# The last pass of a down projection, taken token piece by token piece

### What is the reference?

```python
def rms_norm(x, g):
    xf = x.astype(jnp.float32)
    y = xf * lax.rsqrt(jnp.mean(xf * xf, axis=-1, keepdims=True) + RMS_EPS)
    return (y * g.astype(jnp.float32)).astype(x.dtype)
...
    hf = rms_norm(x, norm_ffn)
    ff = jax.nn.silu(jnp.einsum('btd,df->btf', hf, w_ffn_gate)) * jnp.einsum('btd,df->btf', hf, w_ffn_up)
    return x + jnp.einsum('btf,fd->btd', ff, w_ffn_down)
...
    y_prompt = rms_norm(xp, norm_final)
    y_sample = rms_norm(xs, norm_final)
```

### Which lines change?

The passes become 39, 39 and 8 chunks. In the last pass the order of the loops is turned: the token piece is outside and the output chunk inside. Its weights for all 32 output chunks (`wk`) are loaded during the gate and up matmuls of that pass and kept. The pass before stores the residual by pieces (`xa_p`), and the last pass holds it in 16 tiles of four chunks (`xz`), the first eight used again for the third piece. When a piece is through, its sum of squares, root and reciprocal are taken, and its rows are scaled and stored among the groups of the next piece. The output is stored by pieces (`y_p`).

```diff
-PASSES = ((0, 38), (38, 38), (76, 10))
+PASSES = ((0, 39), (39, 39), (78, 8))
...
+        if ti == len(PASSES) - 1:
+            for pi, (c0, n) in enumerate(OWN):
+                for c in range(KC):
+                    put(new(), pi, "wz", c, ti, c0, n, 0, nch)
+            break
...
-    y_t = dout("y_t", [KC, 128, T])
+    y_p = [dout("y%d" % i, [8, 128, 4 * n]) for i, (_, n) in enumerate(OWN)]
...
+    scaled_at = lambda c: () if c < 4 else (c - 4,) if c < 28 else (2 * c - 32, 2 * c - 31)
...
 # TensorE
+            if g.kind == "wz":
+                if g.pi == 0 and g.a % 8 == 0:
+                    PEe.wait_ge(s_wk[g.a // 8], 128)
+                slot = wk[g.a]
...
+        def last_sums(p):
+            c0, n = OWN[p]
+            PEe.wait_ge(s_az, 31 * (p + 1)); PEe.wait_ge(s_rr, 3)
+            PEe.matmul((Sb[0], Sb[1], Ob)[p][:, 0:n], lhsT=ones_f[:, :], rhs=acc[:, c0:c0 + n], start=True, stop=True).then_inc(s_rs, 1)
...
+            if GR[i].kind == "wz" and GR[i].pi and GR[i].a == 1:
+                last_sums(GR[i].pi - 1)
-        rstd_sums(1)
+        last_sums(2)
...
 # ScalarE
+            elif g.kind == "wz":
+                x = last_rows(g.pi, g.a)[1]
                 A.wait_ge(s_evd, evD[g.gi])
...
+                    A.activation(out=sq[:, 512 * (g.a % 2):512 * (g.a % 2) + n], in_=x, func=AF.Square).then_inc(s_qz, 1)
+                if g.pi and g.a == 1:
+                    last_roots(g.pi - 1)
...
 # VectorE
+            elif g.kind == "wz":
+                t, x = last_rows(g.pi, g.a)
+                if g.a % 4 == 0:
+                    V.wait_ge(s_xz[t], 32 if g.pi == 2 else 16)
+                V.wait_ge(s_mm, g.gi + 1)
+                TT(out=x, in0=ps[:, 0:n], in1=x, op=ALU.add).then_inc(s_evd, 1)
+                if g.a >= 2:
+                    add_last(g.pi, g.a - 1)
+                elif g.a == 0 and g.pi:
+                    add_last(g.pi - 1, 31)
+                if g.pi and g.a == 2:
+                    last_rstd(g.pi - 1)
+                if g.pi:
+                    for c in scaled_at(g.a):
+                        scale_last(g.pi - 1, c)
...
+        def scale_last(p, c):
+            c0, n = OWN[p]
+            x = last_rows(p, c)[1]
+            V.scalar_tensor_tensor(out=x, in0=x, scalar=gfin[:, c:c + 1], in1=rstdB[:, c0:c0 + n], op0=ALU.mult,
+                                   op1=ALU.mult).then_inc(s_y, 1)
...
-        for c in range(KC):
-            V.scalar_tensor_tensor(out=x2[c][:, :], in0=x2[c][:, :], scalar=gfin[:, c:c + 1], in1=rstdB[:, :], op0=ALU.mult,
-                                   op1=ALU.mult).then_inc(s_y, 1)
+        add_last(2, 31)
+        last_rstd(2)
+        for c in range(KC):
+            scale_last(2, c)
...
 # GpSimd, after each gate or up job of the last pass
+            for c in (2 * k, 2 * k + 1):
+                P.dma_start(out=wk[c][:, :, :].rearrange("p (a k) n -> p a (k n)", a=2),
+                            in_=W["w_down"][c][:, cc0 * 128:(cc0 + nch) * 128].rearrange("p (a n) -> p a n", a=2)).then_inc(s_wk[c // 8], 16)
...
 # SyncE
+            if i == FIRST["wd"][-1]:
+                SP.wait_ge(s_mm, i)
+                for t in range(2, 16):
+                    last_load(t, t // 8)
+                for r in range(8):
+                    last_store(0, r)
+                    if r:
+                        SP.wait_ge(s_ys[r - 1], 16)
+                        last_load(r - 1, 2)
+                SP.wait_ge(s_ys[7], 16)
+                last_load(7, 2)
+                for r in range(8):
+                    last_store(1, r)
```

More of the change, by code:

```diff
@@ L152, in plan @@
             if nch > KC:
-                h = nch // 2
+                h = (nch + 1) // 2
                 ld = load(("w_down", c, 0, h, cc0))
-                load(("w_down", c, 0, h, cc0 + h))
+                load(("w_down", c, 0, nch - h, cc0 + h))
             else:
@@ L238, in build @@
     xa_d = dscr("xa_d", [KC, 128, T], F32)
+    xa_p = [dscr("xa%d" % i, [8, 128, 4 * n], F32) for i, (_, n) in enumerate(OWN)]
     GR, LD, GAP, FIRST, ORDER_AB = plan()
@@ L256, in build @@
     for g in GR:
+        if g.kind == "wz":
+            continue
         load_end[g.load] = g.gi + 1
@@ L400, in build @@
     xr = [R.tile([128, T], F32) for _ in range(3)]
-    sg_t = [R.tile([128, 384], F32) for _ in range(4)]
-    x2_z = R.at
+    sg_t = [R.tile([128, 384], F32) for _ in range(3)]
     rstdB = R.tile([128, T], F32); sq = R.tile([128, T], F32); acc = R.tile([128, T], F32)
     ffT = Region(FF, SB_HI).tile([128, PASSES[0][1], T], BF16)
[L405 to L411, removed]
+    wk = [Region(FF + PASSES[-1][1] * T * 2 + 2048 * c, SB_HI).tile([128, 8, 128], BF16) for c in range(31)]
+    wk.append(R.tile([128, 8, 128], BF16))
+    xz_at = [Z0, Z0 + 6144] + [hT_lo + 6144 * i for i in range(10)] + [hT_lo + size([128, KC, T], BF16) + 6144 * i for i in range(4)]
+    xz = [Region(o, SB_HI).tile([128, 1536], F32) for o in xz_at]
     mb = [nc.alloc_psum_tensor("mb%d" % i, [128, 512], F32) for i in range(NMB)]
@@ L448, in build @@
     s_sl = sem("silu_done"); s_gr = sem("gate_scaled")
-    s_x2 = [sem("last_residual_loaded%d" % i) for i in range(KC)]; s_y = sem("y_scaled"); s_yo = sem("y_stored")
+    s_wk = [sem("last_weights_loaded%d" % i) for i in range(4)]; s_xz = [sem("last_residual_loaded%d" % i) for i in range(16)]
+    s_qz = sem("last_rows_squared"); s_az = sem("last_squares_added"); s_y = sem("y_scaled"); s_ys = [sem("y_stored%d" % i) for i in range(16)]
     s_cc = sem("cache_copied"); s_kvn = sem("kv_new_stored")
@@ L484, in own_src, with last_rows @@
         return lambda kc, g: src[:, kc, g.c0:g.c0 + g.n]
+    def last_rows(p, c):
+        n = OWN[p][1]
+        t = (8 if p == 1 else 0) + c // 4
+        return t, xz[t][:, 0:4 * n].rearrange("p (r n) -> p r n", r=4)[:, c % 4, :]
+    scaled_at = lambda c: () if c < 4 else (c - 4,) if c < 28 else (2 * c - 32, 2 * c - 31)
     ab_no = {c: k for k, c in enumerate(ORDER_AB)}
@@ L522, in group @@
         def group(g):
-            PEe.wait_ge(s_w[g.load % NSLOT], w_need[g.load])
-            slot = wslot[g.load % NSLOT]
+            if g.kind == "wz":
+                if g.pi == 0 and g.a % 8 == 0:
+                    PEe.wait_ge(s_wk[g.a // 8], 128)
+                slot = wk[g.a]
+            else:
+                PEe.wait_ge(s_w[g.load % NSLOT], w_need[g.load])
+                slot = wslot[g.load % NSLOT]
             tile = lambda kc: slot[:, kc, :]
@@ L529, in group @@
                 PEe.wait_ge(s_w[(g.load + 1) % NSLOT], w_need[g.load + 1])
-                both, hn = (slot, wslot[(g.load + 1) % NSLOT]), g.nkc // 2
+                both, hn = (slot, wslot[(g.load + 1) % NSLOT]), (g.nkc + 1) // 2
                 tile = lambda kc: both[kc // hn][:, kc % hn, :]
-            src = {"a": attnT, "pb": pooled, "wo": mixT, "g": hfT, "p": hfT, "wd": ffT}.get(g.kind, hT)
+            src = {"a": attnT, "pb": pooled, "wo": mixT, "g": hfT, "p": hfT, "wd": ffT, "wz": ffT}.get(g.kind, hT)
             c0 = g.c0
@@ L667, in sample_gap, with rstd_sums @@
                 ins.then_inc(s_so, 1)
[L669 to L672, removed]
+        def rstd_sums():
+            PEe.wait_ge(s_acc, KC)
             for i, (c0, n) in enumerate(OWN):
@@ L688, in pe @@
             if i == FIRST["gu"][0]:
-                rstd_sums(0)
+                rstd_sums()
             if i in GAP:
@@ L807, in evict @@
                 A.wait_ge(s_evd, evD[g.gi])
-                A.activation(out=sg_t[k % 4][:, 0:n], in_=sg_t[k % 4][:, 0:n], func=AF.Silu).then_inc(s_sl, 1)
-            elif g.kind == "wd" and g.b == len(PASSES) - 1 and g.pi == 2:
+                A.activation(out=sg_t[k % 3][:, 0:n], in_=sg_t[k % 3][:, 0:n], func=AF.Silu).then_inc(s_sl, 1)
+            elif g.kind == "wz":
+                x = last_rows(g.pi, g.a)[1]
                 A.wait_ge(s_evd, evD[g.gi])
-                if g.a:
-                    A.wait_ge(s_acc, KC + g.a)
-                    A.activation(out=sq[:, :], in_=x2[g.a][:, :], func=AF.Square).then_inc(s_q2, 1)
-                else:
-                    A.wait_ge(s_rs, 3)
-                    A.activation(out=acc[:, :], in_=x2[0][:, :], func=AF.Square).then_inc(s_acc, 1)
+                if g.a == 0:
+                    if g.pi == 0:
+                        A.wait_ge(s_rs, 3); A.wait_ge(s_acc, KC)
+                    A.activation(out=acc[:, c0:c0 + n], in_=x, func=AF.Square).then_inc(s_qz, 1)
+                else:
+                    if 31 * g.pi + max(0, g.a - 2):
+                        A.wait_ge(s_az, 31 * g.pi + max(0, g.a - 2))
+                    A.activation(out=sq[:, 512 * (g.a % 2):512 * (g.a % 2) + n], in_=x, func=AF.Square).then_inc(s_qz, 1)
+                if g.pi and g.a == 1:
+                    last_roots(g.pi - 1)
         def pool_extra(kc, half):
@@ L871, in sample_gap, with rstd_roots, last_roots @@
```

(94 more changed lines are left out.)

### What does the profiler show before the change?

The page is one execution under the profiler, slowest core; times in us unless marked ns, Lnnn a source line. Parts: engine busy times, 40 slices in busy tenths (PEclk is TensorE's granted clock), DMA queues, the critical chain, the costliest instruction groups (busy, mean ns, idle before and its releaser), DMA issues.

```text
span 7056.4 us, 112701 instructions; the slowest of 8 cores (7007.1 to 7056.4 us)
## 1 busy us (share of the span) xinstructions
PE 6852.2 (97%) x46880; PEld 4531.4 (64%) x46880; DVE 1696.2 (24%) x2977; ACT 861.9 (12%) x1384; POOL 313.3 (4%) x591
## 2 busy tenths in 40 slices
PE   8999988999999999999999999999999999999995
PEld 3655555666766666666666666666666666666663
DVE  2388600243321222212111111100111111100125
ACT  2410000233443000011000000000000000000001
POOL 0000000000000000000000000000000000000000
PEclk7899999999999999999999999999999999999997
DMA  4855666555556555677555555566655555566657
GB/s 120 204 144 145 174 163 163 137 114 138 127 123 129 115 108 111 125 152 153 117 111 117 113 112 112 130 138 142 126 114 116 112 114 112 127 139 143 124 133 173
DMA packets 201291, 929.69 MB, mean 132 GB/s; under 512 B 23552, under 2 KB 32416, under 8 KB 152544
## 3 DMA queue, kind: packets, MB, share of 16 engines
q0 software_dynamic: 86832, 482.42, 40.9%
q1 hardware_dynamic: 113968, 440.06, 19.6%
HBM read 1233.96 MB, written 259.24 MB: 212 GB/s over the span
## 4 chain that ended last, share of the span: by engine, by line
PE 92%; DMA 4%; DVE 2%; issue 1%; ACT 0%; SPq 0%; DVEq 0%; ACTq 0%
PE mb L563 89%; DMA r<-P_d 2%; PE sb L512 1%; DVE r L1186 1%; DVE r L1059 1%; PE tb L597 1%; PE ob L606 1%; PE sb L588 0%; DMA r<-x_oth 0%; DVE r L1053 0%; DMA r<-x_own 0%; PE tb L574 0%; DMA r<-kv_d 0%; DMA r<-x_row 0%; DVE r L1051 0%
## 5 line engine op out<-in xcount | busy, mean ns | idle before, releaser
L563 PE MATMUL mb<-r,r 128*128 128x384 bf16 (+3 forms) x44608 | 6654.6, 311 | 90.7 <-DMA r<-P_d 50.8
L563 PEld LDWEIGHTS mb<-r,r 128*128 128x128 bf16 x44608 | 4352.1, 98 | 2344.4 <-issue 153.5
L808 ACT ACTIVATE r<-r 128x384 f32<-128x384 f32 (+1 forms) x258 | 125.9, 489 | 3305.2 <-DVE r L1011 3305.2
L1011 DVE TENSOR_TENSOR r<-mb,r 128x384 f32<-128x384 f32 (+1 forms) x258 | 132.7, 515 | 1054.6 <-PE mb L563 1054.4
L1030 DVE TENSOR_TENSOR r<-mb,r 128x384 f32<-128x384 f32 (+1 forms) x288 | 145.1, 513 | 985.6 <-PE mb L563 977.9
L1019 DVE TENSOR_TENSOR r<-mb,r 128x384 bf16<-128x384 f32 (+1 forms) x258 | 132.8, 515 | 956.6 <-PE mb L563 956.6
L1205 POOL DMA_DIRECT2D r<-w_in x152 | 80.8, 532 | 2592.5 <-PE mb L563 2458.5
L1083 DVE SCALAR_TENSOR_TENSOR r<-r,sb 128x384 f32<-128x384 f32 (+1 forms) x224 | 111.2, 532 | 261.2 <-PE sb L588 252.2
L983 DVE TENSOR_TENSOR r<-mb,r 128x384 f32<-128x384 f32 (+1 forms) x96 | 49.2, 512 | 452.4 <-PE mb L563 450.7
L1059 DVE SCALAR_TENSOR_TENSOR r<-r,r 128x1016 bf16<-128x1016 bf16 x128 | 154.8, 1209 | 0.0
L1205 POOL DMA_DIRECT2D r<-w_down x160 | 84.8, 533 | 1206.6 <-PE mb L563 1196.9
(11 more groups left out here) (111 smaller groups left out, 1533.5 us busy)
## 6 DMA issues: line engine op xcount, KB each, us to landing
r<-w_in POOLq DMA_DIRECT2D x152, 1024.0 KB, 10.4
r<-w_gate POOLq DMA_DIRECT2D x86, 1024.0 KB, 10.0
r<-w_upf POOLq DMA_DIRECT2D x86, 1024.0 KB, 10.6
r<-w_down POOLq DMA_DIRECT2D x128, 608.0 KB, 10.5
xa_d<-r SPq DMA_DIRECT2D x96, 514.0 KB, 4.9
r<-xa_d SPq DMA_DIRECT2D x96, 514.0 KB, 11.8
ks<-ck SPq DMA_DIRECT2D x72, 512.0 KB, 4.2
vs<-cv SPq DMA_DIRECT2D x72, 512.0 KB, 4.2
```

Source lines behind the costliest of these rows:

```text
L563: ins = PEe.matmul(mb[g.gi % NMB][:, 0:g.n], lhsT=tile(kc), rhs=rhs(kc), start=(kc == 0), stop=(kc == g.nkc - 1))
L808: A.activation(out=sg_t[k % 4][:, 0:n], in_=sg_t[k % 4][:, 0:n], func=AF.Silu).then_inc(s_sl, 1)
L1011: TT(out=sg_t[k % 4][:, 0:n], in0=ps[:, 0:n], in1=rstdB[:, c0:c0 + n], op=ALU.mult).then_inc(s_evd, 1)
```

### How long did it take before?

| | before |
|---|---|
| time, median of 3 runs | 7076.17 us (7048.0 to 8187.27) |
| time of the profiled execution | 7057.53 us |
| its span, slowest core | 7056.4 us (cores from 7007.1) |
| TensorE busy | 6852.2 us, 97% of the span |
| VectorE busy | 1696.2 us, 24% |
| ScalarE busy | 861.9 us, 12% |
| chain that ended last | PE 92%, DMA 4%, DVE 2%, issue 1% |
| last of 40 slices (176 us each) | PE 5 tenths, DMA 7 tenths, 173 GB/s |

### What was predicted before the run?

TensorE bounds first, then, with it idle, VectorE and the stores. Moved matmuls 27.5, last pass 139, end 26 and sums and waits 4 make 196 us against 227: 31 less than 7057.5, so 7027 us, range 6996 to 7062.

### Did it help?

Change in run time: -0.61%.

| | before | after |
|---|---|---|
| median of 7 runs each | 7061.89 us | 7027.95 us |
| ratio after to before, 95% interval | | 0.9939 (0.9918 to 0.9960) |
| profiled execution: time, span | 7057.53, 7056.4 us | 7007.5, 7006.5 us |
| start of the last stage, slowest core | 6829.2 us | 6847.1 us |
| from there to the end | 227.2 us | 159.4 us |

The last stage is counted from the load of the first residual row in the kernel before, 0.9 us behind the last gate and up matmul, and from the eviction of the last gate and up group in the changed one.

The account below looks back on a forecast made before the run.

Parts of the forecast that it names:

- The range: Whole kernel: 6996 to 7062 us around 7027; chance 0.96 of a time within 2% of the kernel before.
- the sum over the last stage: From 6829.2 us to the end: 27.5 + 139 + 26 + 4 = 196 us against 227, so 31 us less.
- Two chunks move and don't vanish: Last pass of the down projection: two of ten chunks, 27.5 us of matmuls, move into the earlier passes.
- VectorE binds two of three pieces: Last pass: VectorE sets the second piece at 52 us and the third at 45; with 41.5 first, about 139.
- The part behind the last matmul: End of kernel: 6 us of sums, root and reciprocal, 13 of scaling, some 7 for last stores, so 26.
- sums and first waits: Last stage: an allowance of 4 us added to the matmul and end terms.
- a rate that the forecast took for given: Last stores of y, behind the scaling: some 7 us at the 288 GB/s seen.
- The half clock as a way to no gain: Last pass: TensorE, waiting for VectorE, gets clock 0.50; pieces two and three take 83 and 56 us, total 7069 us.
- The kept weights: Last gate and up stretch: they add half to the weight traffic, with DMA engines 48% busy; expected to fit.

### Why was the prediction right, and for which reasons?

The time was forecast at 7027 us and came out at 7028. That the two agree to 1 us is luck: the forecast took 31 us of gain off the profiled 7057.5, the runs show some 43 (28 to 58), and the profiled execution of the changed kernel took 7007.5. The range held, and so did the mechanism for the most part; the sum over the last stage was 31 us of gain, and the traces show 40. The main cause of the measured gain: what lies behind the last eviction of the matmuls fell from 81.3 to 22.8 us, against 25 us that the matmuls of the last pass and the two moved chunks now cost more. By the traces, on the slowest core of each (a third version had the pieces and the early residual, 15 kept weight tiles in place of 32, and all scaling and stores behind the last matmul):

| us | before | pieces, scaling at the end | after |
|---|---|---|---|
| wait for the first residual | 7.3 | 0 | 0 |
| matmuls of the last pass, to the last eviction | 138.7 | 116.4 | 136.7 |
| last eviction to the (last) scaling | 13.4 | 5.1 | 6.4 |
| scaling and stores behind it | 67.9 | 52.4 | 16.4 |
| stage | 227.3 | 173.9 | 159.5 |
| with the 27.5 moved to earlier passes | 227.3 | 201.4 | 187.0 |

- **Two chunks move and don't vanish: 27.5 us.** This is 2/10 of the 137.7 us that the matmuls took; it is an estimate. The matmuls did move: the mean core started the last stage at 6807 to 6813 us in the four profiled executions with the old lengths of the passes, and at 6838 to 6844 in three with the new ones. The new lengths alone, in the old order, gave no gain: one run took 7080.7 us, against a median of 7065.1.
- **VectorE binds two of three pieces: right.** Forecast were 41.5, 52 and 45 us; from the last eviction of one piece to that of the next they took 41.6, 50.6 and 44.4. With the additions of squares and the early scalings cut to 8 columns the last two took 43.3 and 31.1 us and the stage 137.2 instead of 159.4 us: VectorE costs 22 us there. The additions took 550 to 555 ns with 384 columns and 423 to 425 with 260. The Trainium skill's page "VectorE: DVE Perf Modes" (the section on the TRN2 errata) puts an fp32 addition of two tensors with N columns at (N + 151)/0.96 ns, so by estimate 557 and 428; the trace agrees to within 1.5% (550 and 423 for the additions within SBUF).
- **The part behind the last matmul: right but for the last store.** Forecast were 6, 13 and 7 us, measured 6.4, 12.9 and 3.5. Another 4 us had been set aside for sums and first waits and were not needed. These 8 us are most of the gain that the sum lacked.
- **Why that part is so much shorter: only half seen.** The forecast put it down to scaling and stores moved beside matmuls. With both put back behind the last matmul the stage grew by 14 us only: 36 us come back behind the matmuls, and VectorE, relieved, gives 20 back within them. The other 26 us come without any overlap: 7 from the early residual (seen in the two traces, not tried alone), 8 because only a 260-column piece is summed, rooted and inverted at the end, 15 from faster stores, less 5 for matmuls that still wait at the borders of the pieces. Of the old wait of 7.25 us for the first residual row TensorE stood still for 4.65 us, since it had three groups to go on with; most of the rest came behind it, at a granted clock of 0.50, where 16 matmuls took 4.91 us against 124 in 17.80 at 1.00:

```profile
6835.40:6842.20 6.80, 4.91 (x16) 2.42 (x17) 1.92 (x4) 1.06 (x1) 0.00 (x0) 0.50 1.02 266
6842.20:6860.00 17.80, 17.80 (x124) 11.88 (x122) 9.54 (x15) 4.24 (x4) 2.12 (x4) 1.00 1.00 277
```

- **The stores bound the old end, at a rate that the forecast took for given.** With three rows in four left unstored, the old kernel ended 56 instead of 81 us after its last eviction. The stores ran at 230 GB/s while the neighbouring core stored too, because a row was 4112 bytes and the next one began right behind it: with rows of 4096 bytes that start 4160 bytes apart they ran at 352 GB/s, and the part from the last square to the end took 62.4 instead of 80.7 us. The rows of 6144 and 4160 bytes in the changed kernel's layout, too, have lengths and starts that are multiples of 64 bytes, and with all stores at the end they ran at 355; whether 64 is the step that counts was not tried.
- **The half clock as a way to no gain: it came for a moment only.** The forecast's strongest rival had the second and third piece run at 1.2 GHz throughout, in 83 and 56 us. The granted clock was 1.00 in the second piece, with TensorE busy for 45.8 of 51 us, and 0.94 in the third, with 33.2 of 43.5. It fell to 0.50, which is 1.2 GHz, for 3.4 us at the border between the two, behind a wait of TensorE of 3.4 us, and again behind the last matmuls; the short waits for PSUM banks within the pieces, of 0.9 us at most, did not bring it down.
- **The kept weights: they fit.** The DMA share rose from 0.48 to 0.80 beside the last gate and up matmuls, and TensorE was busy for 249 of 249 us.
- **The whole time.** The profiled executions differ by 50 us: 40 of the last stage, and 10 because the slowest core before had come late to it (6829.2 us, the mean of its cores 6808).

### What carries over to other kernels?

Work set beside matmuls is worth its length only as far as the engine that does it has idle time there: count its operations per group against TensorE's, since here 36 us taken from the end cost 20 in the middle. Before overlapping a tail, ask what holds it; here it was stores, and a quarter of the tail was the shape of their rows: a change of pitch and length alone took 18 us off it (the run that showed this left the last 4 of 1028 columns unstored). Measure such a change by the stage it touches, not by the whole time.

### What did the runs show of the hardware?

- Sixteen bytes more per row cost more than a quarter of the store rate: rows of 4112 bytes at a pitch of 4112 (from the start of one row to the next) went out at some 230 GB/s, of 4112 at a pitch of 4160 at 255, of 4096 at a pitch of 4160 at 352. Nearly all of it showed only while the neighbouring core stored too: in the kernel before, when core 7 ended at 7041.6 us, the rate of core 6 rose from 233 to 385 GB/s with the same rows, and in the run with the changed pitch core 4 went from 255 to 405 when core 5 ended at 7010.5. The other pairs of cores (0 and 1, 2 and 3) show the same rise. Whether it arises in the DMA engines or in HBM was not tried.
- The Trainium skill's page "DMA: Bandwidth & Descriptors" (section "Bandwidth") says that with both cores of an HBM domain streaming each gets roughly 358 GB/s. The 352 and 355 GB/s here agree, with rows of 4096, 4160 and 6144 bytes; with rows of 4112 bytes it was 230 and 255. The same page of the Trainium skill (section "How a descriptor splits into AXI transactions") splits a descriptor that starts at a multiple of 256 bytes into transactions of 256 bytes and one for what is left over. By estimate such a row of 4112 bytes would take 17 transactions instead of 16, so some 6% more; the measured loss, 255 against 352 GB/s, is far larger.
- In the profiled execution of the kernel before, the granted clock of cores 4 and 5 fell to 0.81 at about 6845 us, during their last pass, and stayed there to its end; the 930 matmuls of the pass on the chain took 156 and 158 us instead of 137 to 138, with TensorE busy throughout. Cores 6 and 7 of the same die stood at 1.00 meanwhile. Cores 4 and 5 were not the slowest, and nothing above rests on this.
